# Context heads spread among latent heads in a one-core inference step

### What does this kernel compute?

```python
def block_attention(q, k, v):
    ...
    def one_block(qi):
        s = jnp.einsum('bqhgd,bkhd->bhgqk', qi, k, preferred_element_type=jnp.float32) * scale
        p = jax.nn.softmax(s, axis=-1).astype(v.dtype)
        return jnp.einsum('bhgqk,bkhd->bqhgd', p, v)
...
def odd_mixer(h, w_in, w_out, q_norm_w, k_norm_w, ctx_k=None, ctx_v=None):
    q, k, v = _split(h @ w_in, (ATT_Q, ATT_KV, ATT_KV))
    q = rmsnorm(q.reshape(b, t, ATT_HEADS, ATT_HD), q_norm_w)
    k = rmsnorm(k.reshape(b, t, ATT_KV_HEADS, ATT_HD), k_norm_w)
    ...
    if ctx_k is None:
        o = block_attention(q, k, v)
    else:
        q, k = axial_rope(q), axial_rope(k)
        o = block_attention(q, jnp.concatenate([ctx_k, k], axis=1), jnp.concatenate([ctx_v, v], axis=1))
    return o @ w_out, k, v
```

### What does the change do?

The order of units becomes, for each of the four latent blocks of 128 queries, two latent groups, one half of a context group, a latent group, the other half, and a latent group: 20 units, 16 of them latent and 4 context. The values of a pair are multiplied in one visit, in even steps. The cached keys and values are loaded at the start of the layer, and the keys are turned during the third group of the input projection. The first staged query group and the first two scores come ahead of the second staging; the value evictions by ScalarE, the swap and sine of the last rotated tile and the last two rotations on GpSimd move into the attention. The output pieces of four pairs may now belong to two blocks.

```diff
@@ -2125,6 +2126,9 @@
                              w[:, 4 * m:4 * m + 4, SLAB * r:SLAB * r + SLAB]).then_inc(w_in[s], 16)
 
         def sp_odd(sp):
+            sp.wait_ge(mod_ready, MOD_ALL)
+            sp.dma_start(ck[:, :, :], ins["cache_k"][0, 0]).then_inc(od_in, 16)
+            sp.dma_start(vals[:, TT, :].rearrange("p (h d) -> p h d", h=KVH), ins["cache_v"][0, 0]).then_inc(od_in, 16)
             sp.dma_start(halves[:, :], ins["c_half"]).then_inc(oc_in, 16)
             for r, v in enumerate((ins["q_norm_w"], ins["k_norm_w"])):
                 for half in range(2):
@@ -2144,9 +2148,6 @@
             sp_odd_out_slab(sp, 2)
             sp.wait_ge(ko_out, 1)
             sp.dma_start(outs["new_cache_k"][0, 0], k_out[:, :].rearrange("p (h d) -> p h d", h=KVH)).then_inc(out_done, 16)
-            sp.wait_ge(group_mm, GROUPS["odd_in"] + 6)
-            sp.dma_start(ck[:, :, :], ins["cache_k"][0, 0]).then_inc(od_in, 16)
-            sp.dma_start(vals[:, TT, :].rearrange("p (h d) -> p h d", h=KVH), ins["cache_v"][0, 0]).then_inc(od_in, 16)
             sp.wait_ge(vo_out, 1)
             sp.dma_start(outs["new_cache_v"][0, 0], vals[:, 0, :].rearrange("p (h d) -> p h d", h=KVH)).then_inc(out_done, 16)
...
@@ -2198,8 +2199,10 @@
         def pe_odd_2a(pe):
             pe_set_sums(pe, 0, 4)
             pe_set_sums(pe, 1, 5)
+            pe_cached_turn(pe)
 
         def pe_odd_2b(pe):
+            pe.wait_ge(cached, 4)
             pe_set_spread(pe, 0)
 
         def pe_odd_3a(pe):
...
@@ -2241,8 +2244,6 @@
                     mm = nc.tensor.transpose(ps[:, 4 + b // 2, c:c + P], proj[:, V0 + t, b * P:(b + 1) * P], ident[:, :])
                 mm.then_inc(vo_mm, 1)
             pe_swap(pe, 8)
-            pe.wait_ge(vo_out, TT)
-            pe_swap(pe, 9)
 
         def act_set_squares(act, p):
             act.wait_ge(group_out, GROUPS["odd_in"] + p + 1)
@@ -2263,6 +2264,7 @@
             act_split(act, g0 + 3, 1)
             act_set_squares(act, 0)
             act_set_squares(act, 1)
+            act_cached_high(act)
             act_set_root(act, 0, 4)
             act_set_root(act, 1, 5)
             act_split(act, g0 + 4, 0)
@@ -2280,6 +2282,8 @@
             act.wait_ge(ko_mm, 1)
             nc.scalar.copy(k_out[:, :], ps[:, 3, 0:KVH * HD]).then_inc(ko_out, 1)
             act_split(act, g0 + 7, 1)
+
+        def act_values_out(act):
             for b in range(TT):
                 act.wait_ge(vo_mm, min(2 * (b // 2) + 2, TT))
                 nc.scalar.copy(vals[:, b, :], ps[:, 4 + b // 2, 256 * (b % 2):256 * (b % 2) + KVH * HD]).then_inc(vo_out, 1)
...
@@ -2304,14 +2308,16 @@
 
         def dve_odd_in(dve):
             g0 = GROUPS["odd_in"]
+            dve_cached_twice(dve)
             dve.wait_ge(oc_in, 112)
             nc.vector.tensor_copy(head_cols[:, :, :], halves[:, :].unsqueeze(2).to_broadcast([P, 2, 16])).then_inc(sel_ready, 1)
             nc.vector.tensor_copy(spread[:, :, :], rep4[:, 0:17:16].unsqueeze(2).to_broadcast([P, 2, HD])).then_inc(sel_ready, 1)
             for r in range(2):
                 dve_take_group(dve, g0 + r, r, ODD_TILES[r][0])
                 dve_split(dve, g0 + r + 2, r)
-            for p in range(2):
-                dve_set_rec(dve, p)
+            dve_set_rec(dve, 0)
+            dve_cached_low(dve)
+            dve_set_rec(dve, 1)
             dve_set_scale(dve, 0)
             dve_take_group(dve, g0 + 2, 0, ODD_TILES[2][0])
             dve_split(dve, g0 + 4, 0)
...
@@ -2337,17 +2343,19 @@
             dve_set_rec(dve, 4)
             dve_take_group(dve, g0 + 5, 1, ODD_TILES[5][0])
             dve_set_scale(dve, 4)
-            for v in range(8, 10):
-                dve_sin(dve, v)
+            dve_sin(dve, 8)
+
+        def pool_rope(pool, v):
+            q = proj[:, ROPED[v], NCTX:T]
+            pool.wait_ge(rope_mm, v + 1)
+            nc.gpsimd.tensor_tensor(q, q, rope[:, 0, :], ALU.mult).then_inc(roped, 1)
+            pool.wait_ge(roped, 2 * v + 1)
+            pool.wait_ge(rope_sin, v + 1)
+            nc.gpsimd.tensor_tensor(q, q, rt[v % 2][:, :], ALU.add).then_inc(roped, 1)
 
         def pool_odd_in(pool):
-            for v, t in enumerate(ROPED):
-                q = proj[:, t, NCTX:T]
-                pool.wait_ge(rope_mm, v + 1)
-                nc.gpsimd.tensor_tensor(q, q, rope[:, 0, :], ALU.mult).then_inc(roped, 1)
-                pool.wait_ge(roped, 2 * v + 1)
...
+        PAIRS = []
+        GROUP_ORDER = []
+        for n in range(1, TT):
+            PAIRS += [(n, 0, 0), (n, 0, 1), (n, 1, 0), (n, 1, 1), (0, n - 1, 0), (n, 2, 0), (n, 2, 1), (0, n - 1, 1), (n, 3, 0), (n, 3, 1)]
+            GROUP_ORDER += [(n, 0), (n, 1), (0, n - 1), (n, 2), (n, 3)]
+        UNITS = 2 * len(PAIRS)
+
...
-            def values(p, chunks):
-                n, kv = p // 8, (p % 8) // 2
-                last = 0 if n == 0 else 4
+            def values(p):
+                n, kv, half = PAIRS[p]
+                chunks = range(5 if n else 1)
                 pe.wait_ge(at_ta, 2 * p + 2)
-                after(pe, at_td, 2 * p + 2 - AH)
-                if p % 4 == 0 and n:
-                    pe.wait_ge(at_lo, 2 * (n - 1) + (p % 8) // 4 + 1)
-                o = 6 * 512 + (p % 8) * P
+                after(pe, at_td, latents_before(2 * p + 2))
+                if p % 4 == 0:
+                    after(pe, at_lo, p // 4 - 1)
+                o = (6 + (p // 4) % 2) * 512 + (p % 4) * P
                 for i in chunks:
                     for s in range(2):
                         mm = nc.tensor.matmul(psf[64 * s:64 * s + HD, o:o + P], vals[:, (i + 1 if n else 0), kv * HD:(kv + 1) * HD],
-                                              pt[2 * (p % 2) + s][:, i, :], start=(i == 0), stop=(i == last))
-                if chunks[-1] == last:
-                    mm.then_inc(at_o, 1)
+                                              pt[2 * (p % 2) + s][:, i, :], start=(i == 0), stop=(i == chunks[-1]))
+                mm.then_inc(at_o, 1)
 
             pe.wait_ge(kd_in, 128)
             pe.wait_ge(tn_out, OUT0 + 10)
             for u in range(2):
                 scores(u)
-            pe.wait_ge(rope_sin, 10)
+            pe.wait_ge(vo_out, TT)
+            pe_swap(pe, 9)
             for u in range(UNITS + 3):
-                if u == 4:
-                    pe_cached_turn(pe)
-                if u + 2 == AH:
-                    pe.wait_ge(cached, 4)
                 if u + 2 < UNITS:
                     scores(u + 2)
                 if 0 <= u - 1 < UNITS:
                     turn(u - 1)
-                p = (u - 3) // 2 if u % 2 else (u - 4) // 2
-                if p < 0:
-                    continue
-                if u % 2:
-                    values(p, (0,) if p < 8 else (0, 1, 2))
-                elif p >= 8:
-                    values(p, (3, 4))
+                if u == 4:
+                    pe.wait_ge(rope_sin, 10)
+                if u % 2 == 0 and u >= 4:
+                    values((u - 4) // 2)
 
         def act_attention(act):
...
             def stage(g):
-                if g < KVH:
-                    act.wait_ge(tn_out, OUT0 + 2 * g + 4)
+                n, kv = GROUP_ORDER[g]
+                if n == 0:
+                    act.wait_ge(tn_out, OUT0 + 2 * kv + 4)
+                elif n == 1:
+                    act.wait_ge(roped, 2 * (2 * kv + 4))
+                    act.wait_ge(kb_ready, KVH)
+                    act.wait_ge(ko_mm, 1)
                     act.wait_ge(vo_mm, TT)
-                    act.wait_ge(kb_ready, KVH)
-                else:
-                    act.wait_ge(roped, 2 * len(ROPED))
-                    act.wait_ge(at_s, 4 * g - 12)
+                if g >= 5:
+                    act.wait_ge(at_s, units_of(g - 5)[-1] + 1)
                 for odd in range(2):
                     src, high, _ = q_rows(g, odd)
                     cp = nc.scalar.mul(high, src, ASCALE)
...
-                stage(g)
+                for (tiles, cols), src in out_pieces(k):
+                    cp = nc.scalar.copy(h_hi[:, tiles, cols], src)
+                cp.then_inc(at_hi, 1)
+
+            stage(0)
+            act_values_out(act)
+            stage(1)
             for u in range(UNITS + 4):
-                if u == 5:
-                    act_cached_high(act)
                 if u < UNITS:
                     exps(u)
                 if 0 <= u - 2 < UNITS:
                     evict(u - 2)
-                if u % 4 == 1 and u // 4 + 2 < TT * KVH:
+                if u % 4 == 1 and u // 4 + 2 < len(GROUP_ORDER):
                     stage(u // 4 + 2)
                 if u % 8 == 3 and u >= 11:
                     output((u - 11) // 8)
...
-                stage(g)
+                for (tiles, cols), src in out_pieces(k):
+                    lo = nc.vector.tensor_tensor(h_lo[:, tiles, cols], src, h_hi[:, tiles, cols].bitcast(F32), ALU.subtract)
+                lo.then_inc(at_lo, 1)
+
+            stage(0)
```

(109 more changed lines are left out.)

### Where does the old version spend its time?

One profiled execution on the slowest core, in us unless ns is written; L12 is line 12 of the kernel. 1 busy time (PEld: TensorE's weight loads), 2 busy tenths in 40 slices (PEclk: granted clock), 3 DMA queues, 4 the chain that ended last, 5 costly groups with the idle time before them and its releaser, 6 DMA issues.

```text
span 2697.9 us, 47439 instructions
## 1 busy us (share of the span) xinstructions
PE 2622.5 (97%) x18589; PEld 2533.7 (94%) x18589; DVE 1615.2 (60%) x2548; ACT 881.9 (33%) x1445; POOL 290.6 (11%) x248
## 2 busy tenths in 40 slices
PE   7999999999979999999999999999989999999998
PEld 6999999999948999999999999999967799999998
DVE  5797776626585878777764724426667763322335
ACT  5222122523324542211243221125346553221223
POOL 0000000300002400000030000003145530000002
PEclk9999999999999999999999999999989999999999
DMA  8464453322012445545443323224210042222223
GB/s 271 136 181 144 139 156 125 122 69 77 26 32 70 133 129 154 168 135 156 140 140 102 102 77 125 78 78 134 78 44 2 1 140 65 77 77 78 78 76 104
DMA packets 353375, 284.69 MB, mean 106 GB/s; under 512 B 30908, under 2 KB 313656, under 8 KB 353240
## 3 DMA queue, kind: packets, MB, share of 16 engines
q1 hardware_dynamic: 350616, 282.51, 34.6%
q10 hardware_dynamic: 2624, 0.33, 0.1%
HBM read 275.85 MB, written 4.98 MB: 104 GB/s over the span
## 4 chain that ended last, share of the span: by engine, by line
PE 89%; DVE 6%; issue 3%; ACT 1%; DMA 0%; DVEq 0%; SPq 0%; ACTq 0%; POOL 0%; POOLq 0%
PE ps L351 80%; PE ps L2427 1%; PE ps L2440 1%; PE ps L2417 1%; DVE w_lo L326 1%; DVE mod_acc L411 1%; PE ps L2418 1%; DVE x L802 1%; DVE step L1621 0%; DVE a_neg L2525 0%; DVE blocks L1625 0%; DVE pt L2538 0%; DVE mod_t L423 0%; PE ps L2196 0%; DMA x_tok<-in_x_sample_dram 0%
## 5 line engine op out<-in xcount | busy, mean ns | idle before, releaser
L351 PE MATMUL ps<-h_hi,w_hi 128*128 128x320 f32 x3648 | 1134.0, 311 | 5.9 <-DVE h_lo L535 4.2
L351 PE MATMUL ps<-h_hi,w_lo 128*128 128x320 f32 x3648 | 1128.1, 309 | 0.0
L351 PE MATMUL ps<-h_lo,w_hi 128*128 128x320 f32 x3648 | 1127.9, 309 | 0.0
L351 PEld LDWEIGHTS ps<-h_hi,w_hi 128*128 128x128 f32 x3648 | 685.6, 188 | 14.6 <-issue 8.9
L351 PEld LDWEIGHTS ps<-h_lo,w_hi 128*128 128x128 f32 x3648 | 685.6, 188 | 1.0 <-issue 0.5
L351 PEld LDWEIGHTS ps<-h_hi,w_lo 128*128 128x128 f32 x3648 | 685.4, 188 | 0.0
L317 ACT CAST w_hi<-w_raw 128x1024 fp32r<-128x1024 f32 x376 | 374.7, 1045 | 580.8 <-PE ps L351 553.3
L326 DVE TENSOR_TENSOR w_lo<-w_raw,w_hi 128x1024 fp32r<-128x1024 f32 x376 | 453.2, 1246 | 13.2 <-ACT w_hi L317 8.0
L351 PE MATMUL ps<-hid_hi,w_hi 128*128 128x320 f32 x1408 | 437.0, 310 | 0.0
L351 PE MATMUL ps<-hid_hi,w_lo 128*128 128x320 f32 x1408 | 435.1, 309 | 0.0
L351 PE MATMUL ps<-hid_lo,w_hi 128*128 128x320 f32 x1408 | 435.1, 309 | 0.0
(11 more groups left out here) (302 smaller groups left out, 2102.7 us busy)
## 6 DMA issues: line engine op xcount, KB each, us to landing
w_raw<-in_ffn_w_in_dram SPq DMA_DIRECT2D x176, 512.0 KB, 5.2
mod_raw<-in_mod_w_dram SPq DMA_DIRECT2D x64, 1024.0 KB, 5.2
w_raw<-in_ffn_w_out_dram SPq DMA_DIRECT2D x96, 512.0 KB, 4.4
w_raw<-in_even_w_in_dram SPq DMA_DIRECT2D x28, 512.0 KB, 4.3
w_raw<-in_ffn_w_out_dram SPq DMA_DIRECT2D x32, 384.0 KB, 5.3
mod_first<-in_mod_w_dram SPq DMA_DIRECT2D x4, 2048.0 KB, 14.7
w_raw<-in_even_w_out_dram SPq DMA_DIRECT2D x16, 512.0 KB, 4.3
w_raw<-in_odd_w_out_dram SPq DMA_DIRECT2D x16, 512.0 KB, 4.4
```

Source lines behind the costliest of these rows:

```text
L351: mm = nc.tensor.matmul(ps[:, 4 * s + 2 * n + b, 0:HALF], w[s][:, k, cols], tile_of(v, k)[:, b * HALF:(b + 1) * HALF], start=(first and k ...
```

### How fast was the old version?

| What | Value |
|---|---|
| Median of three timed runs | 2701.34 us |
| Span of the profiled execution | 2697.9 us |
| TensorE matmul, busy | 2622.5 us, 97% |
| VectorE, busy | 1615.2 us, 60% |
| ScalarE, busy | 881.9 us, 33% |
| GpSimd, busy | 290.6 us, 11% |

### What was predicted before the run?

Attention was taken as bound by nearly full TensorE, waiting where it waits for in-order VectorE. Terms -23 + 14 + 3 - 3 + 13 + 3 = +7 us gave 2708 us, between 2692 and 2720.

### Faster or slower?

The edit hardly moved the run time (+0.47%).

The changed kernel takes 2713.99 us in the median of four runs (2711.28 to 2716.61), the kernel before 2701.67 us in runs beside it. The ratio is 1.0047, with a 95% interval from 1.0035 to 1.0059: 12.3 us slower.

The account below looks back on a forecast made before the run.

Parts of the forecast that it names:

- the path through VectorE: Attention, between a latent pair's two turns: maximum, staging and eviction follow each other, 2.5 us from turn to turn.
- a wait of 1.2 us at each staged turn: Latent pairs with staging: only 1.33 us of TensorE work lies in the gap, so it waits 1.2 instead of 0.4.
- a wait of 0.2: The 16 other latent pairs, without staging in the gap: about 0.2 us more each, 3 us in all.
- The single visit: Latent pairs' values all behind the second head: 13 us more at 16 staged pairs, 3 us at 16 others.
- The spread order: Context heads spread among latent heads: 23 us stretch removed, 14 us back for them, 3 us for the slow clock.
- 23 us of context heads: Context heads' stretch in the old attention, 1996.02 to 2018.85, 22.8 us at clock 0.50: the change takes it away.
- 14 us for the spread heads: The same sixteen context heads, spread, still cost an estimated 0.9 us each, below the present 1.4; 14 us come back.
- 3 us for latent heads under the slow clock: Start of attention: latent heads now stand there and meet the slow clock, estimated 3 us more.
- The start: Attention start: beginning after one staged query group, last rotation behind the first scores, should save about 3 us.
- The prediction's rival: Context pairs give VectorE slack to run ahead; the single visit's 16 us vanish, about 2690 us; chance of faster 0.24.

### Why was the prediction right?

**The cause.** The change is 12.3 us slower because the value matmuls, gathered into one visit behind every second turn, no longer fill TensorE's gap between the two turns of a pair. In that gap VectorE has to take a maximum, stage a query group every fourth head, and evict the first turn's blocks before the second turn may start. Two kernels show it from both sides: the single visit alone, put into the kernel before, took 2716.86 us against 2701.23, and the changed kernel with two visits again took 2700.94 us. A third shows which part of VectorE's work it is: with the single visit kept and only the staging moved behind the eviction, the changed kernel took 2701.65 us.

**The direction and the mechanism held.** The prediction was 2708 us, between 2692 and 2720, slower; 2713.99 us was measured. It read off the kernel before that the path through VectorE takes 2.5 us from one turn to the next, and counted what TensorE would have left to put beside it. It called for a wait of 1.2 us at each staged turn, one with a staging of queries in the gap before it, in place of 0.4. The wait is 1.40 in place of 0.41, and 1.82 where the next heads are context heads, whose scores fill the gap even less. First a turn before the change, then two after it:

```profile
2053.43 0.74 PE L2427 MATMUL ps<-ident,tmp_a 128*128 128x128 f32 x5 [0.41 <-DVE pt L2538]
```

```profile
2042.94 0.74 PE L2462 MATMUL ps<-ident,tmp_a 128*128 128x128 f32 x5 [1.40 <-DVE pt L2569]
2052.55 0.74 PE L2462 MATMUL ps<-ident,tmp_a 128*128 128x128 f32 x5 [1.82 <-DVE pt L2569]
```

In all three cases the turn starts 2.70 or 2.71 us after the turn before it: VectorE's path sets this gap with or without the values in it. The values taken out of it make the gap behind the second turn longer, 2.61 us in place of 1.92 to 1.95. Where no staging falls into the gap, the prediction called for a wait of 0.2 and the traces have mostly 0.4 to 0.6.

**The single visit: 16 us forecast, 13.1 to 15.6 measured.** In the old order of heads, with the single visit alone, the forecast's account holds: the waits are longer than forecast, but the visit itself is shorter, 1.24 us in place of 1.40 for the same twenty matmuls. Four latent heads took 8.80 us before and 9.85 us so; from the first latent turn to the last it is 135.6 us before (2016.12 to 2151.72) and 151.6 us (2016.41 to 2168.02), 16.0 us more, close to the 15.6 measured. In the changed kernel the loss of 13.1 us is made up otherwise. The forecast counted sixteen staged turns with a long wait. There are fourteen, as the staging ends ahead of the last eight heads, and only eight of them wait 1.40 to 1.82 us; one waits 2.29 at the start, two 0.83 to 0.84, and three, in the later of the two latent pairs that stand between context pairs, only 0.24 to 0.25, for GpSimd. Against the changed kernel with two visits the wait for the eviction is 11.5 us more, and the shorter visits give back about 5 (32 times 0.16). Three falls of TensorE's clock among the later latent heads, which the forecast did not have, add about 4.7 (worked out at the end). These three make 11, an estimate; what the rest is was not tried.

**The spread order: 6 us of gain forecast, about 1.5 found.** The forecast took away 23 us of context heads, and put back 14 us for the spread heads and 3 us for latent heads under the slow clock. With two visits the turns from the first to the last head took 1996.22 to 2152.55 us, 156.3, against 1993.88 to 2151.72, 157.8, before. Two terms were too kind. Among latent heads a context head does not cost 0.9 us: with two visits a block of 16 latent and 4 context heads takes 39.4 us (from 2010.23 to 2128.56 for three blocks); with 2.20 us for each latent head, as before, 4.2 us are left for four context heads, 1.06 each, 17 us in all. Then the second turn waited 2.29 us at the start, which the forecast did not have. The slow clock there, put at 3 us, was not tried by itself; in the kernel with the staging a step later the clock stayed at 1.00, and the fifth turn came 10.25 us behind the first in place of 11.22, so that about 1 us is likely. The forecast also took the first links of two kinds in the chain of waits for the first turns, when it put the context heads' stretch at 22.8 us: 1996.02 is the third context head's, 2018.85 the second latent head's. The true stretch, 1993.88 to 2016.12, is as long, 22.2 us.

**The start: 3 us of gain forecast, 0.6 found.** The first turn came 11.7 us behind the input projection's last matmuls before the change (1982.21 to 1993.88), and 11.1 us after it (1985.11 to 1996.20). The scores do start earlier, but the first head is now a latent one, whose maximum, exponentials and scaling run over 640 keys in place of 128.

**The sum came nearer than its terms.** The spread order and the start were to give back 9 us and gave about 2; the single visit was to cost 16 us and cost 13.1 in this kernel. The two errors work against each other, so that +7 us stands against +12.3 measured. The direction rests on the mechanism; that the number is only 6 us off owes something to luck.

**The way it could have ended faster did not come.** The prediction's rival was that context pairs, which need no eviction by VectorE, let it run ahead so that the waits vanish. VectorE cannot run ahead here: the maximum that stands before the eviction needs the scores which TensorE computes just before the first turn. So each waits for the other in turn, and ahead of a block's first context pair, where TensorE has only a context head's short scores in the gap, the wait is longer, 1.82 us. Only in the later latent pair between two context pairs, three times, does VectorE's staged path get short enough: it takes a context head's maximum there, 0.29 us in place of 0.82, and the wait falls to 0.24 or 0.25 us. With everything of the change but the single visit the kernel is level with the one before, 2700.94 against 2701.23 us, 0.9998 times its time, between 0.9988 and 1.0007: what the spreading saves in the context stretch is nearly all given back between the latent heads and at the start. How much of the part given back is the slow clock and how much the waits was not tried by itself.

### What carries over to other kernels?

Where two engines hand work to and fro and each works in order, count the work that fills each gap between two dependent instructions, not the sum over a period: gathering work into one visit leaves the total and empties one of the gaps. Before moving work, list what stands in the partner's queue between the event that releases it and the result that is waited for; what isn't needed there, like the staging here, belongs into the longer gap. A stretch at a low clock or with idle engines is worth its length less what its work costs in the new place, and that cost has to be measured among its new neighbours.

### What did the runs show of the hardware?

VectorE's staging of 64 x 256 numbers takes 0.42 us as a rule, two of them 0.85 us, but 1.28 and 1.39 us at the start of the changed attention, beside GpSimd's scaling and rotations. The kernel before has three such at its start, 1.04, 1.39 and 1.38 us, beside the last rotations. The chain of waits after the change, and GpSimd's instructions in that stretch:

```profile
1996.36 1.28 DVE q_ctx L2550
1997.65 1.39 DVE q_ctx L2550
1999.24 0.47 DVE pt L2569
1999.84 1.30 PE ps L2462 x5
```

```profile
1994.89 2.47 POOL L2599 TENSOR_TENSOR tmp_a<-tmp_a,a_rec 128x640 f32<-128x640 f32 x2 [9.08 <-DVE a_rec L2562]
1997.32 1.44 POOL L2351 TENSOR_TENSOR proj<-proj,rope 128x512 f32<-128x512 f32 x1
1998.84 1.33 POOL L2354 TENSOR_TENSOR proj<-proj,rt 128x512 f32<-128x512 f32 x1
```

Each of the two stagings ends 0.28 us behind the end of a GpSimd instruction, and the second turn waits 2.29 us for what follows them. The Trainium skill, page "SBUF — State Buffer", section "SBUF: two separate sides", says that a VectorE operation with two inputs in SBUF and a GpSimd operation that reads SBUF exclude each other for a whole instruction; the 1.28 and 1.39 us in place of 0.42 agree with that. The kernel with the staging a step later agrees as well. Eight of its pairs of stagings start 0.43 to 0.77 us before a scaling on GpSimd ends, and take 1.15 to 1.49 us, the longer the more they overlap; those that overlap by 0.12 us or less take 0.85. One of the eight, and the scaling that it meets:

```profile
2045.57 1.36 DVE L2550 SCALAR_TENSOR_TENSOR q_st<-proj,q_st 64x256 fp32r<-64x256 f32 x2
```

```profile
2044.96 1.25 POOL L2599 TENSOR_TENSOR tmp_b<-tmp_b,a_rec 128x640 f32<-128x640 f32 x1 [1.80 <-DVE a_rec L2562]
```

TensorE's clock fell to half, 1.2 GHz, three times among the latent heads of the changed kernel, each time shortly after a wait of 1.82 us; a fourth such wait, before 2010.13 us, brought no fall. The first fall; columns: stretch, length, busy us of PE, PEld, DVE, ACT and POOL, granted clock, DMA share and GB/s:

```profile
2050.00:2052.00 2.00, 0.73 (x8) 0.58 (x5) 1.88 (x5) 1.23 (x4) 0.00 (x0) 1.00 0.03 8
2052.00:2054.00 2.00, 1.45 (x15) 1.31 (x17) 1.23 (x4) 0.37 (x1) 1.97 (x2) 0.87 0.00 0
2054.00:2056.00 2.00, 2.00 (x17) 1.67 (x14) 0.00 (x0) 0.55 (x3) 0.49 (x1) 0.50 0.00 0
```

The twenty value matmuls in it took 2.12 us in place of 1.24. From the turn that waited 1.82 us to the second turn behind it, the three stretches with a fall took 5.26, 5.24 and 5.19 us, and the one without 3.66. That is about 1.6 us for each fall, and 4.7 us in all, more than a third of the 12.3 us. It is a cost that the waits bring with them here: neither the changed kernel with two visits nor the one with the staging a step later, which lack these waits, has a fall between 2010 us and its last values. It is not the main one: the kernel before with the single visit alone had no such fall and lost 15.6 us all the same.
